# Second projection: values computed with tokens stationary and weights moving, rotary blocks exchanged by copies

## The diff under test

The ten value chunks are no longer computed as the others. For chunks 10 and 11, 12 to 15 and 16 to 19, the tokens are the stationary operand and the weights move: two products of 128 tokens by 256 or 512 columns, and for the last 16 tokens one product of 128 columns per chunk, each on its own group of 32 columns of the array, all in a bank of its own. The results have tokens on partitions, so the transposes are gone; ScalarE copies them out. The rotation by a product is replaced by four copies of 32 partitions on ScalarE, that exchange neighbouring blocks, and the sign goes into the sine table; VectorE multiplies the copy by the sine. The steps of the norms keep their places, inside the value chunks where those are wide.

```diff
-V_TURN = 25
+VALUE_CHUNKS = {10: (2, 8, (5, 6, 7)), 12: (4, 0, (2, 3, 0)), 16: (4, 4, (5, 6, 7))}
+HEAD_CHUNKS = [j for j in range(36) if not 10 <= j < 20]
+N_HEADS = len(HEAD_CHUNKS)
...
-    rot = np.zeros((P, P))
     half, quarter = 64, 32
-    for base in (0, half):
-        for m in range(quarter):
-            rot[base + quarter + m, base + m] = -1.0
-            rot[base + m, base + quarter + m] = 1.0
-    t["rotate"] = rot
...
-    t["rope_sin"] = np.sin(ang)
+    t["rope_sin"] = np.sin(ang) * np.where(np.arange(P) % half < quarter, -1.0, 1.0)[:, None]
...
-        sined = [V[:, 0, 4 * i:4 * i + 3, :].rearrange("p a b -> p (a b)")[:, 0:L] for i in range(2)]
+        sined, swapped = [[va[:, 2 * n + i, :] for i in range(2)] for n in range(2)]
...
+        for b in range(W_IN2, W_B):
+            done = [j for j in HEAD_CHUNKS if j < 4 * (b - W_IN2 + 1)]
+            last_use[b] = ("proj2", len(done) + max(0, 4 * (b - W_IN2 + 1) - 36))
+        for n in range(len(VALUE_CHUNKS)):
+            last_use[W_IN2 + 2 + n] = ("values_made", n + 1)
...
-                e -= 3
-                if 0 <= e < 10:
-                    pe.wait_ge(S("qk_normed"), e + 1)
-                    if e >= 2:
-                        pe.wait_ge(S("qk_sined"), e - 1)
-                    if e == 0:
-                        pe.wait_ge(S("block2_in"), 48)
-                    src = qb[:, e, :] if e < 8 else kb[:, e - 8, :]
-                    mm(bank(5 + e % 2)[:, 0:L], cst2("rotate"), src, start=True, stop=True).then_inc(S("qk_turned"), 1)
-                e = j - V_TURN
-                if 0 <= e < 10:
-                    pe.wait_ge(S("proj2_taken"), 20 - RAW_IN)
-                    if e >= 1:
-                        pe.wait_ge(S("V_kept"), e)
-                    src = va[:, e, :] if e < 8 else vb[:, e - 8, :]
-                    for t, (t0, nt) in enumerate(QC):
-                        last = nc.tensor.transpose(bank(7)[0:nt, t * P:(t + 1) * P], src[:, t0:t0 + nt], ident)
-                    last.then_inc(S("V_turned"), 1)
-
-            def first_taken(j):
-
-                if j < RAW_IN:
-                    pe.wait_ge(S("raw_taken"), 3 * RAW_UP + j + 1)
-                else:
-                    pe.wait_ge(S("proj2_taken"), j + 1 - RAW_IN)
-
-            dense_product("proj2", lambda kc: u[:, kc, :], L, end=W_IN2 + 9, done=RAW_IN, skip=RAW_IN,
-                          wait_rhs=lambda kc: pe.wait_ge(S("stream_normed"), kc + 1),
-                          wait_bank=lambda e, j: first_taken(j), after=rotate_heads)
-            pe.wait_ge(S("proj2_taken"), 36 - RAW_IN)
+            def taken(j):
+
+                return S("proj2_taken"), HEAD_CHUNKS.index(j) + 1 - RAW_IN
+
+            def head_chunk(j):
+
+                n = HEAD_CHUNKS.index(j)
+                if n >= 4:
+                    before = HEAD_CHUNKS[n - 4]
+                    if before < RAW_IN:
+                        pe.wait_ge(S("raw_taken"), 3 * RAW_UP + before + 1)
+                    else:
+                        pe.wait_ge(*taken(before))
+                if 20 <= j < 23:
+                    pe.wait_ge(S("V_kept"), 6)
+                w, c = block_view(W_IN2 + j // 4), j % 4
+                for kc in range(KD):
+                    if j == RAW_IN:
+                        pe.wait_ge(S("stream_normed"), kc + 1)
+                    last = mm(bank(n % 4)[:, 0:L], w[:, kc, c * P:(c + 1) * P], u[:, kc, :], start=kc == 0, stop=kc == KD - 1)
+                last.then_inc(S("proj2"), 1)
+
+            def value_chunks(j):
+
+                chunks, e, banks = VALUE_CHUNKS[j]
+                if j == 12:
+                    pe.wait_ge(*taken(8))
+                elif j == 16:
+                    pe.wait_ge(S("V_kept"), 3)
+                w, c0 = block_view(W_IN2 + j // 4), j % 4
+                for kc in range(KD):
+                    for t, (t0, nt) in enumerate(QC[0:2]):
+                        mm(bank(banks[t])[:, 0:chunks * P], u[:, kc, t0:t0 + nt], w[:, kc, c0 * P:(c0 + chunks) * P],
+                           start=kc == 0, stop=kc == KD - 1)
+                    for c in range(chunks):
+                        last = mm(bank(banks[2])[32 * c:32 * c + 16, 0:P], u[:, kc, QC[2][0]:L],
+                                  w[:, kc, (c0 + c) * P:(c0 + c + 1) * P], start=kc == 0, stop=kc == KD - 1)
+                    if kc == KD - 1:
+                        last.then_inc(S("values_made"), 1)
+                    if (kc + 1) % (KD // chunks) == 0:
+                        rotate_heads(j + kc * chunks // KD)
+
+            for j in range(RAW_IN, 36):
+                if j % 4 == 0:
+                    have_block(pe, W_IN2 + j // 4)
+                if j in VALUE_CHUNKS:
+                    value_chunks(j)
+                elif j in HEAD_CHUNKS:
+                    head_chunk(j)
+                    rotate_heads(j)
+            pe.wait_ge(S("proj2_taken"), N_HEADS - RAW_IN)
...
-                    pe.wait_ge(S("V_kept"), 10)
+                    pe.wait_ge(S("V_kept"), 9)
...
+            def keep_values(n, first, t):
+
+                act.wait_ge(S("values_made"), n + 1)
+                chunks, e, banks = VALUE_CHUNKS[first]
+                if t < 2:
+                    last = A(V[:, t, e:e + chunks, :], bank(banks[t])[:, 0:chunks * P].rearrange("p (e c) -> p e c", e=chunks),
+                             ACT.Copy)
+                else:
+                    for c in range(chunks):
+                        last = A(V[0:16, 2, e + c, :], bank(banks[2])[32 * c:32 * c + 16, 0:P], ACT.Copy)
+                last.then_inc(S("V_kept"), 1)
+
+            def swap_blocks(e):
+
+                act.wait_ge(S("qk_normed"), e + 1)
+                if e >= 2:
+                    act.wait_ge(S("qk_sined"), e - 1)
+                src = qb[:, e, :] if e < 8 else kb[:, e - 8, :]
+                for q in range(4):
+                    here, there = slice(32 * q, 32 * q + 32), slice(32 * (q ^ 1), 32 * (q ^ 1) + 32)
+                    last = A(swapped[e % 2][here], src[there], ACT.Copy)
+                last.then_inc(S("qk_swapped"), 1)
+
             act.wait_ge(S("lam_sums"), 2)
             for j in range(RAW_IN, 36):
                 e = j - QK_NORM
                 if 0 <= e < 10:
                     if e == 0:
                         act.wait_ge(S("raw_taken"), 3 * RAW_UP + RAW_IN)
-                        act.wait_ge(S("proj2_taken"), 10 - RAW_IN)
+                        act.wait_ge(S("proj2_taken"), HEAD_CHUNKS.index(9) + 1 - RAW_IN)
                     head_square("qk", e, qb[:, e, :] if e < 8 else kb[:, e - 8, :])
-                act.wait_ge(S("proj2"), j + 1)
-                dst = (qb[:, j, :] if j < 8 else kb[:, j - 8, :] if j < 10 else vb[:, j - 10, :] if j < 12
-                       else va[:, j - 12, :] if j < 20 else qa[:, j - 20, :] if j < 28 else ka[:, j - 28, :])
-                A(dst, bank(j % 4)[:, 0:L], ACT.Copy).then_inc(S("proj2_taken"), 1)
+                if j in HEAD_CHUNKS:
+                    n = HEAD_CHUNKS.index(j)
+                    act.wait_ge(S("proj2"), n + 1)
+                    dst = (qb[:, j, :] if j < 8 else kb[:, j - 8, :] if j < 10 else qa[:, j - 20, :] if j < 28
+                           else ka[:, j - 28, :])
+                    A(dst, bank(n % 4)[:, 0:L], ACT.Copy).then_inc(S("proj2_taken"), 1)
                 if 0 <= e < 10:
                     head_root("qk", e)
+                if 0 <= e - 1 < 10:
+                    swap_blocks(e - 1)
+                for n, first in enumerate(VALUE_CHUNKS):
+                    if 0 <= j - first - VALUE_CHUNKS[first][0] < 3:
+                        keep_values(n, first, j - first - VALUE_CHUNKS[first][0])
...
-                    dve.wait_ge(S("qk_turned"), e + 1)
+                    dve.wait_ge(S("qk_swapped"), e + 1)
                     if e >= 2:
                         dve.wait_ge(S("qk_rotated"), e - 1)
-                    tt(sined[e % 2], bank(5 + e % 2)[:, 0:L], cst2("rope_sin"), ALU.mult).then_inc(S("qk_sined"), 1)
+                    tt(sined[e % 2], swapped[e % 2], cst2("rope_sin"), ALU.mult).then_inc(S("qk_sined"), 1)
...
-            for e in range(10):
-                dve.wait_ge(S("V_turned"), e + 1)
-                V_.tensor_copy(V[:, 0:2, e, :], bank(7)[:, 0:2 * P].rearrange("p (t c) -> p t c", t=2))
-                V_.tensor_copy(V[0:16, 2, e, :], bank(7)[0:16, 2 * P:3 * P]).then_inc(S("V_kept"), 1)
```

More of the change, by code:

```diff
@@ L162, in placed @@
     return out, at
-LATE = ("rotate", "rope_cos", "rope_sin", "dist0", "dist1", "dist2", "slot", "slopes")
+LATE = ("rope_cos", "rope_sin", "dist0", "dist1", "dist2", "slot", "slopes")
 _widths = [(n, v.shape[1]) for n, v in constant_tables().items()]
@@ L407, in two_blocks @@
         kb = m2.take(2, L)
-        vb = m2.take(2, L)
+        m2.take(2, L)
         last_ee = m2.take(2, L)
@@ L1374, in gate_chunk @@
                 if gates_until(GATE_TURNS[j], gate_bank(j)):
```

(10 more changed lines are left out.)

## What the kernel has to compute

```python
# u: [272, 1024], w_in: [1024, 6656], heads of 128; all float32
qa, ka, va, qb, kb, vb, gates_a, gates_b = split(u @ w_in)
va: 8 heads; vb: 2 heads            # 10 value chunks of 128 columns
qb, kb = rms_norm_2(qb, g_qnorm), rms_norm_2(kb, g_knorm)    # 8 + 2 heads

def rotate(x, ang):                 # on each half (64) of a head
    m = ang.shape[-1]               # 32
    x1, x2 = x[..., :m], x[..., m:]
    return concatenate([x1 * cos - x2 * sin, x2 * cos + x1 * sin], axis=-1)

oa = diff_attention(qa, ka, va); ob = gqa_attention(rotate(qb), rotate(kb), vb)
```

## Baseline

| | before |
|---|---|
| median of 3 runs | 1221.52 us (1221.25 to 1225.78) |
| profiled execution | 1218.8 us, span 1217.0 us |
| mean granted TensorE clock | 0.998 of full |
| busy: TensorE matmul / weight load | 1154.8 us (95%) / 799.9 us (66%) |
| busy: VectorE / ScalarE / GpSimd | 563.7 (46%) / 341.7 (28%) / 129.1 us (11%) |
| chain that ended last | TensorE 85%, VectorE 8%, ScalarE 3%, issue 2% |

### Its profile

One profiled execution on the slowest core, in us unless ns is written; L12 is line 12 of the kernel. 1 busy time (PEld: TensorE's weight loads), 2 busy tenths in 40 slices (PEclk: granted clock), 3 DMA queues, 4 the chain that ended last, 5 costly groups with the idle time before them and its releaser, 6 DMA issues.

```text
span 1217.0 us, 23430 instructions
## 1 busy us (share of the span) xinstructions
PE 1154.8 (95%) x10175; PEld 799.9 (66%) x10175; DVE 563.7 (46%) x1133; ACT 341.7 (28%) x783; POOL 129.1 (11%) x177
## 2 busy tenths in 40 slices
PE   5999988788899999999999999999999989999997
PEld 2444877677788888888888887667687643333322
DVE  4499435556647999981323722563162130000001
ACT  4436254455413221101102102444520132111102
POOL 0002545444001001210000000000000010000000
PEclk9999999999999999999999999999999999999999
DMA  9981000000366444333543133111345459999993
GB/s 392 407 320 61 2 20 22 13 12 22 107 242 277 155 177 152 123 141 142 193 161 136 73 138 139 70 69 70 139 187 197 170 224 411 421 421 421 421 421 142
DMA packets 28262, 225.57 MB, mean 185 GB/s; under 512 B 3520, under 2 KB 5696, under 8 KB 7808
## 3 DMA queue, kind: packets, MB, share of 16 engines
q1 hardware_dynamic: 27616, 222.17, 46.6%
q0 software_dynamic: 400, 1.58, 0.4%
q10 hardware_dynamic: 144, 0.31, 0.1%
HBM read 220.91 MB, written 1.05 MB: 182 GB/s over the span
## 4 chain that ended last, share of the span: by engine, by line
PE 85%; DVE 8%; ACT 3%; issue 2%; POOL 1%; DMA 1%; SPq 0%; DVEq 0%; ACTq 0%
PE ps L840 35%; PE ps L1546 9%; PE ps L1303 6%; PE ps L1382 5%; PE ps L1594 5%; PE ps L972 4%; PE ps L1556 2%; PE ps L1434 2%; PE ps L974 2%; PE ps L872 1%; PE ps L1523 1%; DVE mem L2143 1%; PE ps L1089 1%; ACT mem L1658 1%; PE ps L1319 1%
## 5 line engine op out<-in xcount | busy, mean ns | idle before, releaser
L840 PE MATMUL ps<-mem 128*128 128x256 f32 (+2 forms) x1952 | 475.7, 400 | 1.6 <-DVE mem L2560 1.0
L840 PEld LDWEIGHTS ps<-mem 128*128 128x128 f32 x1952 | 365.3, 189 | 103.3 <-issue 35.7
L2416 DVE SCALAR_TENSOR_TENSOR mem<-ps,mem 128x189 f32<-128x189 f32 (+2 forms) x352 | 148.2, 431 | 12.2 <-ACT mem L1880 1.4
L972 PE MATMUL ps<-mem 64*64 64x64 f32 (+1 forms) x2176 | 99.5, 233 | 19.6 <-DVE mem L2158 5.1
L1546 PE MATMUL ps<-mem 128*34 128x512 f32 x512 | 112.6, 593 | 0.0
L972 PEld LDWEIGHTS ps<-mem 64*64 64x64 f32 x2176 | 84.4, 134 | 34.7 <-issue 10.6
L974 PE MATMUL ps<-mem 64*64 64x64 f32 (+1 forms) x2176 | 98.7, 234 | 2.7 <-issue 2.6
L1658 ACT ACTIVATE mem<-ps 128x512 f32<-128x512 f32 (+4 forms) x110 | 68.2, 640 | 89.6 <-PE ps L974 69.7
L974 PEld LDWEIGHTS ps<-mem 64*64 64x64 f32 x2176 | 83.7, 134 | 3.0 <-issue 2.8
L1546 PEld LDWEIGHTS ps<-mem 128*34 128x34 f32 x512 | 29.6, 112 | 80.0 <-issue 79.9
L1303 PE MATMUL ps<-mem 128*128 128x256 f32 x352 | 76.6, 378 | 0.0
(11 more groups left out here) (321 smaller groups left out, 1255.7 us busy)
## 6 DMA issues: line engine op xcount, KB each, us to landing
mem<-experts SPq DMA_DIRECT2D x96, 1024.0 KB, 14.9
mem<-weights SPq DMA_DIRECT2D x42, 2048.0 KB, 8.5
mem<-late_ada SPq DMA_DIRECT2D x16, 1024.0 KB, 5.6
mem<-weights SPq DMA_DIRECT2D x3, 1536.0 KB, 6.6
mem<-weights SPq DMA_DIRECT2D x8, 512.0 KB, 3.8
mem<-tokens SPq DMA_DIRECT2D x1, 2048.0 KB, 8.0
mem<-mem SPq DMA_DIRECT2D x32, 64.0 KB, 2.1
mem<-consts SPq DMA_DIRECT2D x1, 1519.0 KB, 16.8
```

What stands on the lines that cost most here:

```text
L840: last = mm(bank(j % banks)[:, 0:nn], w[:, kc, c * P:(c + 1) * P], rr(kc), start=kc == 0, stop=kc == KD - 1)
L972: mm(out[hp, 0, j], lhs[hp, 0, j], rhs[hp, 0, j], start=True, stop=True)
L2416: n(stt(out=o, in0=src[:, r0 + dy:r1 + dy, c0 + dx:c1 + dx], scalar=prm("ffn_conv", tap * 2 * NG + j), in1=o, op0=ALU.mult, op1=ALU.add))
```

## Measured

Change in run time: +1.4%.

| | before | after |
|---|---|---|
| median | 1221.38 us (1220.31 to 1225.78, 4 runs) | 1239.62 us (1236.44 to 1242.80, 4 runs) |
| ratio, 95% interval | | 1.0143 (1.0124 to 1.0162) |
| profiled execution / span | 1218.8 / 1217.0 us | 1242.7 / 1240.9 us |
| second projection, first product of chunk 3 to first scores | 613.75 to 748.10: 134.4 us | 620.63 to 771.94: 151.3 us |
| from the first scores to the end | 468.9 us | 469.0 us |

The change made the kernel slower by 18.2 us in the medians. The trace puts 17.0 us into the projection and nothing behind it.

What follows compares the result with a forecast made beforehand. TensorE was taken to bound the second projection without a gap: 44.7 us removed, 42.4 us added (34.4 full products, 7 tails, 1 array changes), 2.3 us less, so 1219.2 us, range 1214.5 to 1225.5.

Steps and rivals of the forecast that it cites:

- What TensorE saves: Second projection: ten rotations, 4.6 us, and ten groups of transposes, 3.3 us, leave TensorE's path; with 36.8 us of value chunks, 44.7 us.
- What the new value products cost: Second projection, values with the weights moving: full products 34.4 us, tails 7 us, array changes 1 us, together 42.4 us on TensorE.
- The first term: Full products of the two full token tiles in the second projection: 8 x (2 x 1.72 + 0.86) = 34.4 us.
- The changes: 24 changes between full array and narrow groups in the second projection: 0 to 0.2 us each, 1 us in all likeliest.
- a forecast gain of 2.3 us: Second projection: 42.4 us added against 44.7 us removed on TensorE, 2.3 us less, passed on to the end.
- ScalarE and VectorE keep up: Second projection: ScalarE's copies, 1.7 us a head, and VectorE's steps keep pace with TensorE's 4.1 us per chunk; nothing added.
- The strongest way to the other side: Second projection: tails don't overlap, 0.11 us each, 0.2 us per switch: 56.8 us, time 1233.6 us; slower had chance 0.09.

## Afterwards

### Why the prediction was wrong

**Main cause of the outcome.** The kernel became 18.2 us slower, 17.0 us of it in the projection, and 14.4 of these because ScalarE's copies for the rotation were given two buffers, which closed a circle of waits over three engines: root, reciprocal, norm, sine product, four copies, square, sum, root. A turn takes 6.2 to 7.4 us where TensorE has 4.1 to 5.0 us of work a head. With four buffers instead of two and nothing else changed the kernel took 1226.0 instead of 1239.6 us, and the projection 136.9 instead of 151.3 us. Of those 14.4 us, 10.3 us are TensorE's idle time ahead of the sums; most of the other 4.1 us is work at the lower clock that followed the pauses (four instructions of 512 columns took 3.30 instead of 1.88 us in one such stretch, and the kept chunks behind the last pause 52.54 us instead of 51.53). The rest of the 17.0 us that the trace shows in the projection, 2.6 us, is dearer work of TensorE. With the two-buffer copies put alone into the kernel before, the values left as they were, the same circle came up and the kernel took 1229.6 us, 8.8 us more than before.

**What TensorE saves.** The prediction took ten rotations, 4.6 us, and ten groups of transposes, 3.3 us, off the path. That was right: with the rotation put back as a product the projection was 4.6 us longer than with the copies on four buffers (141.5 against 136.9 us). The transposes had no run of their own; their 3.3 us are ten rows of 0.33 us in the trace before that are gone after.

**What the new value products cost.** The step gave 34.4 us for the full products, 7 us for the tails and 1 us for changing between the full array and column groups, 42.4 us in all. The first term held: four instructions of 512 columns, in the full flow of work, took 1.72 us wherever no change preceded them, 0.43 us each (the row that it was read from, 7.04 us for 32 that run two at a time, gives 0.44). The tails took 8.1 us, and 5.6 us once they stood in three batches. The changes were the mis-sized term: each return to the full array cost 0.19 us, 24 times, 4.6 us. The range written down for it, 0 to 0.2 us each, held the truth at its end, and the likeliest value was set near the other end with no row behind it. The sum is 47.1 us, more than the 44.7 us that it replaced, so this part alone turned a forecast gain of 2.3 us into a loss: 2.4 us by the sum, 2.6 us in the trace. With the tails of a block gathered behind its full products, 3 changes instead of 24, the kernel took 1217.0 us, 0.24% less than before (interval of the ratio 0.9955 to 0.9997).

The Trainium skill, "TensorEngine Tiling (Array Packing)", section "Key Properties", says that changing the tiling mode, and not just the tile, drains the engine. The trace agrees in that 0.19 us are added to what follows the tails and none where full products follow each other. It is also the length of one weight load of full width (189 ns), which behind tails starts only with its product; a drain beyond that is not shown.

**ScalarE and VectorE keep up.** This is the step that failed. The prediction added up busy time, 1.7 us of copies beside a square and a root against 4.1 us of TensorE's work, and concluded that nothing was added. The busy time was right: 40 copies took 17.1 us, and with four buffers the same copies delayed nobody. But whether engines keep up is not settled by their busy time where each works in order and waits for another. The wait that mattered stood in the diff: the copies of a head wait for the sine product of the head two before, and VectorE's program puts that product behind the norm of a head three further on. Written in heads, copies(e-1) wait for sine(e-3), sine(e-3) comes behind norm(e), norm(e) needs root(e), and square(e+1) comes behind copies(e-1). Adding the durations round that circle (sum, root, reciprocal, norm, the rest of the sine product, copies, square), 0.74 + 0.41 + 1.86 + 0.50 + 0.36 + 1.75 + 0.44 us and the hops between engines, gives 6.3 us. Most of it could be had from the trace before: with that trace's durations for the same steps and the prediction's own 1.7 us for the copies, 0.46 + 0.40 + 1.85 + 0.50 + 0.44 + 1.7 + 0.42 = 5.8 us, already well above 4.1 us.

**The strongest way to the other side.** The prediction named tail products that don't overlap, at 0.11 us each, and 1233.6 us. The tails did overlap: interleaved they took 43 ns each on four column groups and 83 ns on two, in a batch 29 and 58 ns. Its 1233.6 us were nearer to the truth than the forecast, for a reason that did not occur. A slower kernel got a chance of 0.09, and the circle of waits stood in no branch.

### What to carry to other kernels

When a step moves to an engine that works in order and gets a ring of buffers, write for each engine the order of its steps by index and follow every wait once round; if the circle comes back to the next index, its length is a bound on the pace, and a deeper ring is what opens it. Add up busy times only after that. Products on column groups between full products cost a fixed price per change, here about 0.3 us both ways, so gather them: with the same products in three batches the projection took 6.3 us less than with them in 24.

### What the runs showed of the hardware that was not expected

- A weight load that cannot lie under the product ahead shows in full, from two causes: behind products on column groups (0.19 us more for what follows, 24 times), and where the load itself waits for another engine (a sum of squares 0.62 instead of 0.46 us, twice in the kernel with gathered tails, with no change of groups before it).
- Copies of 32 partitions cost ScalarE as much as those of 128: 427 ns against 430 ns for the square of 128 x 272 beside them. Four quarter-height copies are four full copies. The prediction had assumed this; the run confirms it.
- Behind short pauses TensorE's clock fell now and then, and not each time. In the kernel after TensorE paused six times in 41 us ahead of the sums of squares, for 1.24, 1.86, 0.48, 2.37, 1.87 and 2.49 us; behind the second and the last the granted clock fell (0.57 on average from 690 to 694 us and from 717 to 721 us). In the kernel with the copies alone, of five pauses of 1.87 us and one of 0.19 us only the first was followed by a fall (0.65 from 672 to 676 us), and what it cost lay inside the circle of waits. The Trainium skill names two levels, 1.2 and 2.4 GHz, in "TensorE: Matmul & The Clock Gate", section "What's actually happening". The traces agree: the granted clock was 1.00 of full from 684 to 688 us and 0.50 from 691 to 693 us, and full-width weight loads came 0.43 us apart in the first stretch and 0.85 us apart in the second. Four instructions of 512 columns were busy for 1.88 us at the upper level, and for 3.30 us, with a part at each level, from 690.7 us.
- In the first block, whose program is the same in all kernels, the mean granted clock from 200 to 340 us was 1.00 in the profiled execution of before and 0.95 in that of after, and the second projection was reached between 613.8 and 620.6 us in the six traces. The 24 runs of the kernel before range from 1216.3 to 1224.6 us. This is why the effects of 2 to 7 us are read from the length of the projection in the traces, and only their sign from the medians. Why the clock differs there was not tried.
